# Order of a step in the attention heads: values between the two halves of the scores, projection behind both

## The chip, the core and the metric

The kernel runs on one core of one Trainium2 chip. A core has TensorE (matrix products; "PE" in the profile, its weight loads "PEld"), VectorE ("DVE"), ScalarE ("ACT"), GpSimd ("POOL") and SyncE ("SP"), which here issues all DMA transfers of the stage. Each engine has its own instruction stream and takes it in order; they are ordered against each other by semaphores that this kernel sets by hand. The metric is the device time of one execution in microseconds; lower is better.

## The reference

One layer of a hybrid diffusion backbone over 2048 sample tokens (with 256 cached context tokens) and 128 prompt tokens, width 1024: adaLN modulation, a pooling mixer beside differential attention with 6 heads, then a mixture of 16 experts. What matters here is the attention (sample group; q and k of the sample are also turned by an axial rope):

```python
p, q, k, v = project_mixer_inputs(h, w_in, q_norm_g, k_norm_g)   # q, k: RMS-normed, two parts of 64 per head
s = jnp.einsum('bqhnd,bkhnd->bnhqk', q, k).astype(jnp.float32) * (1.0 / math.sqrt(HEAD_DIM))
a = jax.nn.softmax(s, axis=-1)
a = a[:, 0] - lam * a[:, 1]
attn = jnp.einsum('bhqk,bkhv->bqhv', a.astype(v.dtype), v)
attn = (rms_norm(attn, subln_g) * (1.0 - lam_i)).reshape(B, T, ATTN_WIDTH)
```

So per head there are two score matrices over 2304 keys ("halves" c = 0 and c = 1 below), a softmax of each, their weighted difference, and one product with the values.

## The kernel before

Stages run one after the other: conditioning, pooling, **heads**, output, selection, experts. The change is in the heads alone (`stage_heads`, lines 552 to 1221, with `Slot`, `kinds`, `Event` and `run_steps` above it).

The stage is a pipeline of steps (h, i): h = 0 to 6 passes over i = 0 to 16 tiles of 128 tokens (16 is the prompt). A step of pass h does four things. It **projects** tile i for head h (`project`: 24 matmuls of 128x384, h < 6; each fp32 operand is split in a high and a low part, hence three products per block of 128). It finishes the **keys and queries** of the tile projected a step before (`kq`): squares and mean on VectorE, power -0.5 on GpSimd (L1062), scaling on VectorE (L1125), rotation on GpSimd (L1034 to L1048), high part on ScalarE (L980, L981), low part on GpSimd (L1057), six transposes on TensorE (`turn_kq`, L910 and L917), copies out of PSUM on VectorE (L1159, L1163), and the queries go to DRAM. It is the **front** of head h-1 for query tile i: scores of both halves (`scores`, ten matmuls each, L821), maxima on VectorE (`maximum` L1098, `negate`), exponentials with their sums on ScalarE (`exps` L969). It is the **back** of tile i-1: the coefficient from the sums (`coefficient`, L1076 to L1081), five mixes of the two halves on VectorE (`mix`, L1091), 18 blocks turned on TensorE (`turn`, L838) in five groups, copied out of PSUM by ScalarE (three groups, L957) or VectorE (two, `copy_turned`, L1113), and multiplied with the values (`weighted`, L856). The result of the back is scaled, normed, turned and saved (`out`) in the step after. Pass 0 has no front and back, pass 6 no projection; only these two halves of work are left in them.

Beside that the weights of the next head are split in 12 **pieces** (`pieces`: steps 3 to 14 of passes 0 to 4): ScalarE rounds a piece (L1009), VectorE subtracts (L1188). In step 2 the cached keys of the head are split and turned (`turn_past`). SyncE loads the next tile of h (1 MB), the queries' tile, a table, and saves.

The order inside a step is written out by hand for each engine, in its `body`. TensorE's is:

```python
scores(s, 0); project(s, range(KD)); turn_past(s); turn_kq(s); turn_out(s); scores(s, 1); attention_back(s)
```

PSUM has eight banks: five for scores (`ps_s`), two for transposes (`ps_t`), and one (`ps_m`) that the projection and the product with the values share.

Of the kernel before, what the change touches and what calls it, by code (L numbers as in the profile page):

```python
# [466 lines left out]
class Slot:  # L467
# [3 lines left out]
    def __init__(self, h, i, j=None, odd=0, first=None):  # L471
        self.h, self.j, self.odd, self.first = h, j, odd, first
        self.i = i if j is None else first + 2 * j + odd
        ref = i if j is None else first + odd
        self.par = ref % 2
        self.prev_par = 1 - self.par if ref else 0
        self.zero = j is None and i == 0
        self.front, self.back, self.qkv, self.kq, self.out = kinds(h, ref)


def kinds(h, i):

    front = None if h < 1 or h > H else ("prompt" if i == NS else "sample")
    out = back_of(h, i - 1) if i else back_of(h - 1, NS)
    return front, back_of(h, i), h < H and h >= 0, (h < H if i else 1 <= h <= H), out


def back_of(h, i):

    if i:  # L490
        return None if h < 1 or h > H else "sample"
    return "prompt" if 2 <= h <= H + 1 else None


def all_steps():
    return [(h, i) for h in range(H + 1) for i in range(NT)] + [(H + 1, 0), (H + 1, 1)]


class Event:
# [14 lines left out]
    def before(self, s):  # L514
        if s.j is None:
            return self.start[(s.h, s.i)]
        base = self.start[(s.h, s.first)]
        odd_step, even_step = self.per[(s.h, s.first)], self.per[(s.h, s.first + 1)]
        base += odd_step if s.odd else 0
        return base + (odd_step + even_step) * s.j if odd_step + even_step else base  # L520

    def wait(self, eng, s, k=0):
# [5 lines left out]
        else:  # L528
            assert self.start[(s.h, s.first)] + (self.per[(s.h, s.first)] if s.odd else 0) + k > 0
# [10 lines left out]
def run_steps(eng, h, body):  # L540

    first = PIECES_FROM + (2 if h == 1 else 0)
# [9 lines left out]
def stage_heads(nc, g, io, outs):  # L552
# [7 lines left out]
    with ExitStack() as ctx:  # L560
# [63 lines left out]
        def on_front(n_s, n_p):  # L624
            return lambda h, i, front, back, qkv, kq, out: {"sample": n_s, "prompt": n_p, None: 0}[front]

        def on_back(n_s, n_p):
            return lambda h, i, front, back, qkv, kq, out: {"sample": n_s, "prompt": n_p, None: 0}[back]

        def on_qkv(n):  # L630
            return lambda h, i, front, back, qkv, kq, out: n if qkv else 0

        def on_kq(n):
            return lambda h, i, front, back, qkv, kq, out: n if kq else 0

        def on_out(n):
            return lambda h, i, front, back, qkv, kq, out: n if out else 0

# [10 lines left out]
            event(n, on_out(1)) for n in ("o_done", "o_sq_done", "oms_done", "orr_done", "on_done", "oT_ready", "o_hi", "o_lo"))  # L649
        cat_saved = [event(f"cat_saved{q}", on_out(16), q) for q in range(2)]  # L650
# [5 lines left out]
        sq_done, sq_sum, ms_done, r4_done = (event(n, on_qkv(1)) for n in ("sq_done", "sq_sum", "ms4_done", "r4_done"))  # L656
        qkn_done, cos_done, rot_done, lo_done = (event(n, on_kq(1)) for n in ("qkn_done", "cos_done", "rot_done", "qk_lo"))
        sin_done, hi_done, kq_ready, kq_copied = (event(n, on_kq(2)) for n in ("sin_done", "qk_hi", "kq_ready", "kq_copied"))
        qT_saved = [event(f"qT_saved{q}", lambda h, i, f, b, qkv, kq, out: 16 if kq and i else 0, q) for q in range(2)]
# [26 lines left out]
        def _(sp):  # L686
            def loads(t, prior):
# [52 lines left out]

            for n, name in enumerate(("lambda_q1", "lambda_k1", "lambda_q2", "lambda_k2")):
# [5 lines left out]

            def save_out(s):

                o_lo.wait(sp, s, 1)  # L750
                if s.zero:
                    tile, head = NS - 1, s.h - 2
                elif s.j is None and s.i == 1:
                    tile, head = (NS, s.h - 2) if s.out == "prompt" else (0, s.h - 1)
                else:
                    tile, head = s.i - 2, s.h - 1
                sp.dma_start(g.cat[bass.ds(tile, 1), :, 2 + head].rearrange("o p l c -> (o p) l c"),
                             cat[:, s.par].bitcast(F32)).then_inc(cat_saved[s.par].sem, 16)

            def body(s):  # L760
# [18 lines left out]
                if s.kq and not s.zero:  # L779
                    kq_copied.wait(sp, s, 1)  # L780
                    sp.dma_start(qT_dram[s.h % 2, bass.ds(s.i - 1, 1)].rearrange("o p c -> (o p) c"),
                                 qT_out[:, s.par].bitcast(F32)).then_inc(qT_saved[s.par].sem, 16)
                if s.out:
                    save_out(s)

            for h in range(H + 1):
                run_steps(sp, h, body)
            save_out(Slot(H + 1, 0))
            save_out(Slot(H + 1, 1))
            for ev in cat_saved + qT_saved:  # L790
                sp.wait_ge(ev.sem, ev.total)
            sp.wait_ge(ctx_saved, 32 * H)

        @block.tensor
        def _(pe):
            def scores(s, c):
                head = s.h - 1
                if c == 0:
# [26 lines left out]
            def turn(s, n):  # L825
# [4 lines left out]
                if n == 0:  # L830
                    kq_copied.wait(pe, s, 2 if s.kq else 0)
                    aT_dve.wait(pe, s)
                    aT_act.wait(pe, s)
                    o_lo.wait(pe, s, 1 if s.out else 0)
# [6 lines left out]
            def weighted(s, n):  # L841
# [7 lines left out]
                if n == 0:  # L849
                    qk_copied.wait(pe, s, 1 if s.qkv else 0)  # L850
                    v_copied.wait(pe, s, 1 if s.qkv else 0)
                    o_done.wait(pe, s, 1 if s.out else 0)
# [19 lines left out]
            def project(s, ks):  # L872
                if ks[0] == 0:
# [4 lines left out]
                    qk_copied.wait(pe, s)  # L878
                    v_copied.wait(pe, s)
                    o_done.wait(pe, s, 1 if s.out else 0)  # L880
                for k in ks:
                    for a, b in ((0, 0), (0, 1), (1, 0)):
                        mm = nc.tensor.matmul(ps_m[:, 0:W3], hT[:, s.par, a, k, :], w[:, s.h % 2, b, k, :],  # L883
# [4 lines left out]
            def turn_past(s):  # L888
                pe.wait_ge(past_hi, s.h + 1)
                pe.wait_ge(past_lo, s.h + 1)  # L890
                kq_copied.wait(pe, s)
                o_lo.wait(pe, s)
                aT_dve.wait(pe, s)
                aT_act.wait(pe, s)
# [4 lines left out]
                mm.then_inc(past_ready, 1)  # L899

            def turn_kq(s):
# [4 lines left out]
                aT_dve.wait(pe, s)  # L906
                aT_act.wait(pe, s)
# [6 lines left out]
                if s.j is None and s.i == 2 and s.h < H:  # L914
                    pe.wait_ge(past_copied, s.h + 1)
# [5 lines left out]
            def turn_out(s):  # L921

                on_done.wait(pe, s, 1)
                kq_copied.wait(pe, s)
                o_lo.wait(pe, s)
                aT_dve.wait(pe, s)
                aT_act.wait(pe, s)
# [1157 lines left out]
```

## Time and profile before

| | us |
|---|---|
| median of 3 runs (3899.11 to 3906.19) | 3903.11 |
| profiled execution, own time | 3910.01 |
| its span | 3908.3 |
| TensorE busy in the span (86%) | 3378.6 |
| VectorE busy (63%) | 2455.1 |
| ScalarE busy (38%) | 1489.6 |
| GpSimd busy (16%) | 628.1 |

The first projection starts at 298.79 us, the last step of the heads ends at about 2171 us. "Busy" counts the instructions' own time. A number in brackets behind a row of a timeline is the time that the engine sat idle before it, with what ended it. TensorE's matmuls overlap: the time of one ends after the next has started, so the distance between starts is what an instruction occupies.

### The profile page before, as it was taken

The page shows a single profiled execution, that of the slowest core. Times are in us where ns is not written, and L with a number is a line of the kernel's source. Part 1 is how long each engine was busy: PE and PEld are TensorE (multiplying, and loading weights), DVE is VectorE, ACT ScalarE, POOL GpSimd, SP SyncE. Part 2 cuts the span into 40 slices and gives each one's busy share as a digit, 9 for nine tenths or more (in the row PEclk, how much of TensorE's full clock was granted, in tenths as well). Part 3 has the DMA queues.
Part 4 walks back from the last instruction along what each step waited for, and adds up shares of the span by engine and source line. Part 5 has one row for each costly group of instructions (what it writes and reads, how often), then busy time and mean ns, then how long its engine had stood idle before and what let it go on. Part 6 is the DMA issues. An engine that isn't in the chain of part 4 may idle for free. (4 is left out here: it accounts for less than half of the span.)

```text
span 3908.3 us, 69872 instructions
## 1 busy us (share of the span) xinstructions
PE 3378.6 (86%) x23249; PEld 3064.5 (78%) x23249; DVE 2455.1 (63%) x4447; ACT 1489.6 (38%) x2946; POOL 628.1 (16%) x851
## 2 busy tenths in 40 slices
PE   7916799899899899899777499369999999999997
PEld 3416688888888888888666388269999999999997
DVE  3443488888888888888767344445555555555553
ACT  2201255455455455455444111034333344343442
POOL 0004322222222222222100000000010100101000
PEclk9958899999999999999887799579999999999998
DMA  7635533333433433333100454055556655566553
GB/s 291 253 125 199 176 119 112 133 116 118 136 109 115 137 118 116 118 114 115 33 23 19 155 188 188 11 185 174 173 178 191 192 176 173 175 193 187 181 173 88
DMA packets 346828, 564.64 MB, mean 144 GB/s; under 512 B 21462, under 2 KB 259542, under 8 KB 329048
## 3 DMA queue, kind: packets, MB, share of 16 engines
q1 hardware_dynamic: 336476, 527.56, 39.5%
q0 software_dynamic: 10240, 35.66, 4.2%
q8 instruction: 62, 1.02, 0.1%
q14 instruction: 50, 0.41, 0.0%
HBM read 461.39 MB, written 101.76 MB: 144 GB/s over the span
## 5 line engine op out<-in xcount | busy, mean ns | idle before, releaser
L1798 PE MATMUL ps_gu<-xT,e_w 128*128 128x272 f32 x6144 | 789.2, 290 | 5.9 <-DVE xT L1945 5.7
L1798 PEld LDWEIGHTS ps_gu<-xT,e_w 128*128 128x128 f32 x6144 | 779.5, 189 | 9.7 <-issue 9.5
L1940 DVE TENSOR_TENSOR e_w<-e_raw,e_w 128x2048 fp32r<-128x2048 f32 x192 | 439.9, 2292 | 336.9 <-ACT e_w L1865 336.9
L969 ACT ACTIVATE e<-ps_s,negm 128x1024 f32<-128x1024 f32 (+1 forms) x576 | 512.0, 899 | 75.5 <-DVE negm L1106 74.3
L1098 DVE TENSOR_REDUCE mx<-ps_s 128x1 f32<-128x1024 f32 (+2 forms) x588 | 524.9, 935 | 20.2 <-PE ps_s L821 18.8
L883 PE MATMUL ps_m<-w,hT 128*128 128x384 f32 x2448 | 461.1, 344 | 51.1 <-DVE w L1216 48.4
L821 PE MATMUL ps_s<-kT,qT 128*128 128x512 f32 (+1 forms) x1920 | 483.4, 401 | 19.9 <-ACT e L969 16.4
L856 PE MATMUL ps_m<-v,aT 128*128 128x128 f32 x3456 | 461.5, 279 | 30.5 <-ACT aT L957 29.8
L883 PEld LDWEIGHTS ps_m<-w,hT 128*128 128x128 f32 x2448 | 438.7, 195 | 52.6 <-issue 52.2
L856 PEld LDWEIGHTS ps_m<-v,aT 128*128 128x128 f32 x3456 | 418.1, 192 | 51.7 <-issue 36.8
L821 PEld LDWEIGHTS ps_s<-kT,qT 128*128 128x128 f32 x1920 | 372.8, 203 | 95.3 <-issue 17.4
L1817 PE MATMUL ps_gu<-hid,e_w 128*128 128x272 f32 x3072 | 417.6, 292 | 0.0
L1865 ACT CAST e_w<-e_raw 128x2048 fp32r<-128x2048 f32 x192 | 365.5, 1903 | 93.5 <-DMA e_raw<-w_gate 90.6
L1817 PEld LDWEIGHTS ps_gu<-hid,e_w 128*128 128x128 f32 x3072 | 393.0, 188 | 2.1
L1091 DVE SCALAR_TENSOR_TENSOR e<-e,coef 128x512 f32<-128x512 f32 (+1 forms) x480 | 317.6, 695 | 3.4
L838 PE MATMUL ps_t<-ident,e 128*128 128x128 f32 x1728 | 267.5, 284 | 50.9 <-DVE e L1091 43.4
L957 ACT COPY aT<-ps_t 128x512 f32<-128x512 f32 (+1 forms) x294 | 162.5, 581 | 340.1 <-PE ps_t L838 339.7
L1062 POOL TENSOR_TENSOR r<-ms,nhalf 128x4 f32<-128x4 f32 x102 | 103.9, 1019 | 1122.8 <-DVE ms L1199 1122.8
L838 PEld LDWEIGHTS ps_t<-ident,e 128*128 128x128 f32 x1728 | 207.6, 147 | 66.6 <-DVE e L1091 58.2
L1374 PE MATMUL ps_y<-wo,cat_o 128*128 128x512 f32 x816 | 197.2, 398 | 43.9 <-DMA w_router_sb<-w_router 43.1
L1374 PEld LDWEIGHTS ps_y<-wo,cat_o 128*128 128x128 f32 x816 | 153.0, 191 | 75.8 <-DMA w_router_sb<-w_router 43.3
L980 ACT CAST parts<-rot 128x256 fp32r<-128x256 f32 x102 | 41.4, 406 | 409.3 <-POOL rot L1048 409.3
(218 smaller groups left out, 3363.3 us busy)
## 6 DMA issues: line engine op xcount, KB each, us to landing
hT<-hT_d SPq DMA_DIRECT2D x102, 1024.0 KB, 5.1
e_raw<-w_gate SPq DMA_DIRECT2D x64, 1024.0 KB, 5.1
e_raw<-w_up SPq DMA_DIRECT2D x64, 1024.0 KB, 5.1
e_raw<-w_down SPq DMA_DIRECT2D x64, 1024.0 KB, 5.7
tab<-tabs_d SPq DMA_DIRECT2D x102, 256.0 KB, 2.7
slab<-w_ada SPq DMA_DIRECT2D x12, 2048.0 KB, 11.5
qT_d<-qT_out SPq DMA_DIRECT2D x96, 256.0 KB, 2.0
qT<-qT_d SPq DMA_DIRECT2D x96, 256.0 KB, 5.0
```

The source lines that it names most:

```text
L821: mm = nc.tensor.matmul(ps_s[:, at + x - lo:at + y - lo], lhs, keys, start=(half == 0), stop=(half == 1))
L838: mm = nc.tensor.transpose(ps_t[:, n % 2, m * P:m * P + P], src[:, b * P:b * P + P], g.ident[:])
L856: mm = nc.tensor.matmul(ps_m[:, 0:P], aT[:, n % 2, m * P:m * P + P], vals, start=(b == 0), stop=(b == last))
L883: mm = nc.tensor.matmul(ps_m[:, 0:W3], hT[:, s.par, a, k, :], w[:, s.h % 2, b, k, :], start=(k == 0 and a + b == 0), stop=(k == KD - 1 and ...
L969: nc.scalar.activation(out, src, ACT.Exp, bias=negm[:, s.par, c:c + 1], scale=HD ** -0.5, accum_out=acc).then_inc(exp_done.sem, 1)
L1091: nc.vector.scalar_tensor_tensor(a, b, coef[:], a, ALU.mult, ALU.add).then_inc(mixed.sem, 1)
L1098: nc.vector.tensor_reduce(mx[:, c, n:n + 1], ps_s[:, at:at + hi - lo], AX, ALU.max).then_inc(mx_part.sem, 1)
L1374: mm = nc.tensor.matmul(ps_y[:, par, half, :], cat[:, par, k, a, :], w[:, b, k, 512 * half:512 * half + 512], start=(k == 0 and a + b == 0 ...
L1798: mm = nc.tensor.matmul(ps_gu[:, 2 * (s % 2) + f, 0:SLOTS], w_view(s, a)[:, k, f * P:f * P + P], xT[:, b, k, :], start=(k == 0 and a + b = ...
L1817: mm = nc.tensor.matmul(ps_gu[:, 2 * (d % 2) + f, 0:SLOTS], w_view(s, a)[:, k, f * P:f * P + P], hid[:, b, k, :], start=(k == 0 and a + b ...
L1865: nc.scalar.copy(w[:, s % RING, 0, :], raw[:, s % RAW, :]).then_inc(w_hi, 1)
L1940: nc.vector.tensor_tensor(w[:, s % RING, 1, :], raw[:, s % RAW, :], w[:, s % RING, 0, :].bitcast(F32), ALU.subtract).then_inc(w_lo, 1)
```

## The change

It changes the order of work in a step and what belongs to which step. TensorE's order becomes scores of half 0, turns and values of the tile before, scores of half 1, four eighths of the projection, turn of keys and queries, three eighths, turn of the output, one eighth. The finishing of the output moves into the same step as its back, so the step (7, 1) goes away, and squares and power for keys move from the end of a step into the next one. VectorE, ScalarE and GpSimd get new orders; ScalarE's copy of the projected tile and the weight piece come last. Tile 0's first scores wait for the last copies of the projection. In pass 0 a separate order (`first_pass`) is used: the keys of tile i-2 are turned within the projection of tile i, and the projection writes alternately to two banks of `ps_s`, unused in that pass, in place of `ps_m`. SyncE saves queries and output of the step before, and loads the table last. Helpers such as `squares_kq`, `normal_kq`, `split_kq`, `copy_projected`, `rotate` hold the same instructions as before. The core of the diff (of the bodies of ScalarE, GpSimd and VectorE, in this order, the new lines only):

```diff
-    first = PIECES_FROM + (2 if h == 1 else 0)
+    first = PIECES_FROM + (2 if h <= 1 else 0)
...
                     sp.dma_start(qT[:, t.par].bitcast(F32),
                                  qT_dram[(t.h - 1) % 2, bass.ds(t.i, 1)].rearrange("o p c -> (o p) c")
                                  ).then_inc(qT_in[t.par].sem, 16)
-                if t.qkv:
-
-                    if prior is not None:
-                        if t.zero:
-                            return
-                        cos_done.wait(sp, prior, 1 if prior.kq else 0)
-                        sin_done.wait(sp, prior, 2 if prior.kq else 0)
-                    load_tab(t)
...
                     t = Slot(s.h, s.i + 1) if s.i < NS else Slot(s.h + 1, 0)
+                p = previous(s)
                 loads(t, s)
+                if p is not None and p.kq and not p.zero:
+                    save_q(p)
+                if p is not None and p.back:
+                    save_out(p)
...
-                if s.out:
-                    save_out(s)
+                if t.qkv and not t.zero:
+                    cos_done.wait(sp, s, 1 if s.kq else 0)
+                    sin_done.wait(sp, s, 2 if s.kq else 0)
+                    load_tab(t)
 
...
+        def projected(s):
+
+            return ps_m[:, 0:W3] if s.h else ps_s[:, 512 * s.par:512 * s.par + W3]
 
...
+                        qk_copied.wait(pe, s)
+                        v_copied.wait(pe, s)
...
                         pe.wait_ge(w_hi, PIECES * (s.h + 1))
                         pe.wait_ge(w_lo, PIECES * (s.h + 1))
-                    qk_copied.wait(pe, s)
-                    v_copied.wait(pe, s)
-                    o_done.wait(pe, s, 1 if s.out else 0)
+                    free = s if s.h else previous(s)
+                    if free is not None:
+                        qk_copied.wait(pe, free)
+                        v_copied.wait(pe, free)
+                    o_done.wait(pe, s, 1 if s.back else 0)
...
+            def first_pass(s):
+
+                p = previous(s)
+                project(s, range(6))
+                if s.j is None and s.i == 2:
+                    turn_past(s, p)
+                if p is not None and p.kq:
+                    turn_kq(p)
+                project(s, range(6, KD))
 
             def body(s):
                 if s.front:
                     scores(s, 0)
+                if s.back:
+                    attention_back(s)
+                if s.front:
+                    scores(s, 1)
                 if s.qkv:
-                    project(s, range(KD))
+                    project(s, range(4))
                 if s.j is None and s.i == 2 and s.h < H:
-                    turn_past(s)
+                    turn_past(s, s)
                 if s.kq:
                     turn_kq(s)
-                if s.out:
+                if s.qkv:
+                    project(s, range(4, 7))
+                if s.back:
                     turn_out(s)
-                if s.front:
-                    scores(s, 1)
-                if s.back:
-                    attention_back(s)
-
-            for h in range(H + 1):
+                if s.qkv:
+                    project(s, range(7, KD))
+
...
+            def first_pass(s):
+
+                if s.j is None and s.i == 2:
+                    split_past(s)
+                copy_projected(s)
+                if s.kq:
+                    split_kq(s)
+                if pieces(s):
+                    split_piece(s)
+
...
             def body(s):
...
+                if s.back:
+                    for n in range(act_copies(s)):
+                        copy_turned(s, n)
                 if s.front:
                     exps(s, 0)
...
                 if s.back:
...
+                    square_out(s)
+                if s.kq:
+                    split_kq(s)
+                if s.j is None and s.i == 2 and s.h < H:
+                    split_past(s)
                 if s.front:
                     exps(s, 1)
+                if s.qkv:
+                    copy_projected(s)
+                if pieces(s):
+                    split_piece(s)
 
...
+            def first_pass(s):
+
+                p = previous(s)
+                if s.kq:
+                    rsqrt_kq(s)
+                if p is not None and p.kq:
+                    low_kq(p)
+                if s.kq:
+                    rotate(s)
+
             def body(s):
                 if s.kq:
...
+                    rsqrt_kq(s)
+                    rotate(s)
+                    low_kq(s)
+                if s.back:
                     oms_done.wait(pool, s, 1)
                     on_done.wait(pool, s)
                     nc.gpsimd.tensor_tensor(orr[:], oms[:], g.nhalf[:, 0:1], ALU.pow).then_inc(orr_done.sem, 1)
...
+
...
+            def first_pass(s):
+
+                p = previous(s)
+                if s.kq:
+                    squares_kq(s)
+                    normal_kq(s)
+                if s.j is None and s.i == 2:
+                    past_low(s)
+                if p is not None and p.kq:
+                    copy_kq(p)
+                if pieces(s):
+                    split_piece(s)
+
...
             def body(s):
...
+                if s.back:
+                    coefficient(s)
+                    mix(s, 0)
+                if s.back == "sample":
+                    mix(s, 1)
                 if s.front:
                     maximum(s, 0, 0)
...
+                if s.back == "sample":
+                    mix(s, 2)
                 if s.front:
                     for n in range(1, len(groups_of(s.front))):
                         maximum(s, 0, n)
                     negate(s, 0)
...
                 if s.back == "sample":
                     mix(s, 3)
                     mix(s, 4)
+                if s.kq:
+                    squares_kq(s)
+                if s.back == "sample":
                     for n in range(ACT_COPIES, 5):
                         copy_turned(s, n)
+                if s.kq:
+                    normal_kq(s)
+                if s.back:
+                    evacuate(s)
+                if s.front:
+                    maximum(s, 1, 0)
+                if s.back:
+                    mean_square(s)
+                if s.front:
+                    for n in range(1, len(groups_of(s.front))):
+                        maximum(s, 1, n)
+                    negate(s, 1)
+                if s.back:
+                    normal_out(s)
+                if s.j is None and s.i == 2 and s.h < H:
+                    past_low(s)
+                if s.kq:
+                    copy_kq(s)
                 if pieces(s):
...
+                    split_piece(s)
+                if s.back:
+                    split_out(s)
 
             dve.wait_ge(lam_loaded, 16 * 5)
             pairs = parts[:, :, 0, :].rearrange("p (a b) d -> p a b d", b=2)
...
```

## Rows read from the trace of the kernel before

**Rows 1.** Windows by stage: stretch, length, busy us (x instructions) per engine, clock, DMA
```profile
298.79:449.06 150.27, 102.86 (x509) 96.81 (x509) 44.62 (x114) 21.17 (x79) 65.56 (x98) 0.87 0.52 181
1079.92:1286.05 206.13, 190.00 (x1262) 173.18 (x1262) 177.78 (x386) 105.39 (x266) 55.19 (x85) 1.00 0.33 114
1286.05:1366.55 80.50, 71.39 (x463) 64.82 (x463) 64.29 (x149) 36.66 (x96) 23.02 (x36) 0.98 0.44 144
1652.72:1854.63 201.91, 188.19 (x1260) 173.24 (x1260) 173.75 (x374) 102.67 (x254) 55.15 (x85) 1.00 0.33 116
1932.80:2137.31 204.51, 158.35 (x900) 140.06 (x900) 144.24 (x302) 90.61 (x204) 6.50 (x12) 0.81 0.07 22
```
**Rows 2.** Timeline of VectorE, two steps: start us, us, engine, line, operation, tiles, [idle before]
```profile
949.54 0.34 DVE L1168 TENSOR_SCALAR cat_h<-ps_t,sg 128x128 fp32r<-128x128 f32 x1
...
950.18 1.41 DVE L1091 SCALAR_TENSOR_TENSOR e<-e,coef 128x512 f32<-128x512 f32 x2
...
951.50 2.68 DVE L1098 TENSOR_REDUCE mx<-ps_s 128x1 f32<-128x1024 f32 x3
...
954.48 1.14 DVE L1091 SCALAR_TENSOR_TENSOR e<-e,coef 128x512 f32<-128x512 f32 x2
...
956.06 0.69 DVE L1113 COPY aT<-ps_t 128x512 f32<-128x512 f32 x1 [0.44 <-PE ps_t L838]
...
957.51 0.41 DVE L1188 TENSOR_TENSOR w<-w_raw,w  x1
...
957.85 0.42 DVE L1194 TENSOR_TENSOR qk<-qk 128x256 f32<-128x256 f32 x1
...
958.75 0.17 DVE L1199 TENSOR_SCALAR ms<-sq 128x4 f32<-128x4 f32 x1
...
1900.35 0.16 DVE L1076 TENSOR_REDUCE l<-l 128x2 f32<-128x6 f32 x1
...
1901.00 0.75 DVE L1091 SCALAR_TENSOR_TENSOR e<-e,coef 128x512 f32<-128x512 f32 x1
```
**Rows 3.** Timeline of TensorE, steady step and last pass
```profile
931.02 0.65 PE L910 MATMUL ps_t<-ident,parts 128*128 128x128 f32 x4 [0.60 <-POOL parts L1057]
...
931.73 0.27 PE L928 MATMUL ps_t<-ident,on 128*128 128x128 f32 x1
...
943.54 4.36 PE L883 MATMUL ps_m<-w,hT 128*128 128x384 f32 x24
...
1910.92 1.50 PE L856 MATMUL ps_m<-v,aT 128*128 128x128 f32 x12
...
1912.17 2.33 PE L821 MATMUL ps_s<-kT,qT 128*128 128x512 f32 x10
```
**Rows 4.** Timeline of ScalarE, a step of the first pass
```profile
346.98 0.40 ACT L980 CAST parts<-rot 128x256 fp32r<-128x256 f32 x1 [7.51 <-POOL rot L1048]
...
347.49 0.36 ACT L994 COPY qk<-ps_m 128x256 f32<-128x256 f32 x1
...
347.91 0.41 ACT L1009 CAST w<-w_raw  x1
```
**Rows 5.** Page, costliest groups: the exponentials; busy us, mean ns of one
```profile
L969 ACT ACTIVATE e<-ps_s,negm 128x1024 f32<-128x1024 f32 (+1 forms) x576 | 512.0, 899 | 75.5 <-DVE negm L1106 74.3
```
**Rows 6.** Timeline of GpSimd and VectorE together
```profile
826.77 0.73 POOL L1057 TENSOR_TENSOR parts<-rot,parts 128x256 fp32r<-128x256 f32 x1
826.78 0.74 DVE L1081 SCALAR_TENSOR_TENSOR coef<-l,rl,neglam 128x1 f32<-128x1 f32 x1
```
**Rows 7.** Line 1081 over all steps: duration ns min/median/max, first and last start
```profile
L1081 DVE SCALAR_TENSOR_TENSOR coef<-l,rl,neglam x102: 219/487/740, 469.6 to 2163.5; 128x1 f32<-128x1 f32 x102
```
**Rows 8.** Timeline of the first pass: squares, rotation's end, last projection
```profile
306.25 0.42 DVE L1194 TENSOR_TENSOR qk<-qk 128x256 f32<-128x256 f32 x1 [7.61 <-ACT qk L994]
...
310.70 0.72 POOL L1048 TENSOR_TENSOR rot<-cosp,sinp 128x256 f32<-128x256 f32 x1
...
437.21 5.98 PE L883 MATMUL ps_m<-w,hT 128*128 128x384 f32 x24
```

More of the change, by code:

```diff
@@ L477, in __init__, with previous @@
         self.zero = j is None and i == 0
-        self.front, self.back, self.qkv, self.kq, self.out = kinds(h, ref)
+        self.front, self.back, self.qkv, self.kq = kinds(h, ref)
 def kinds(h, i):
     front = None if h < 1 or h > H else ("prompt" if i == NS else "sample")
-    out = back_of(h, i - 1) if i else back_of(h - 1, NS)
-    return front, back_of(h, i), h < H and h >= 0, (h < H if i else 1 <= h <= H), out
-def back_of(h, i):
     if i:
-        return None if h < 1 or h > H else "sample"
-    return "prompt" if 2 <= h <= H + 1 else None
+        back = None if h < 1 or h > H else "sample"
+    else:
+        back = "prompt" if h >= 2 else None
+    return front, back, h < H, (h < H if i else 1 <= h <= H)
+def previous(s):
+    if s.j is not None:
+        return Slot(s.h, None, s.j, s.odd - 1, s.first)
+    if s.i:
+        return Slot(s.h, s.i - 1)
+    return Slot(s.h - 1, NS) if s.h else None
 def all_steps():
-    return [(h, i) for h in range(H + 1) for i in range(NT)] + [(H + 1, 0), (H + 1, 1)]
+    return [(h, i) for h in range(H + 1) for i in range(NT)] + [(H + 1, 0)]
 class Event:
@@ L528, in wait @@
         else:
-            assert self.start[(s.h, s.first)] + (self.per[(s.h, s.first)] if s.odd else 0) + k > 0
+            assert self.start[(s.h, s.first + s.odd)] + k > 0
             eng.wait_ge(self.sem, value)
@@ L746, in _ @@
             loads(Slot(0, 0), None)
[L748 to L758, printed above, removed]
+            load_tab(Slot(0, 0))
             def body(s):
@@ L905, in turn_kq @@
                 o_lo.wait(pe, s)
[L906 to L907 removed]
+                aT_dve.wait(pe, s, dve_copies(s))
+                aT_act.wait(pe, s, act_copies(s))
                 for c in range(2):
@@ new lines, in copy_projected @@
+            def copy_projected(s):
+                qkv_ready.wait(act, s, 1)
+                if s.kq:
+                    qkn_done.wait(act, s, 1)
+                nc.scalar.copy(qk[:].rearrange("p j d -> p (j d)"), projected(s)[:, 0:2 * P]).then_inc(qk_copied.sem, 1)
+                if s.j is None and s.i == NS:
+                    dst = vp[:, s.h % 2, :]
+                    if s.h >= 2:
+                        act.wait_ge(ctx_saved, 32 * (s.h - 1))
+                        pv_part.wait(act, s)
+                else:
+                    dst = v[:, s.h % 2, bass.ds(NPAST + s.i, 1), :].rearrange("p o c -> p (o c)")
+                nc.scalar.copy(dst, projected(s)[:, 2 * P:3 * P]).then_inc(v_copied.sem, 1)
@@ new lines, in rotate, with halves @@
+            def rotate(s):
+                qkn_done.wait(pool, s, 1)
+                tab_in[s.prev_par].wait(pool, s, 0)
+                t = tab[:, s.prev_par]
+                nc.gpsimd.tensor_tensor(cosp[:], qkn[:], t[:, 0], ALU.mult).then_inc(cos_done.sem, 1)
+                def halves(x, b):
+                    return x.rearrange("p j (a b c) -> p (j a) b c", a=2, b=2)[:, :, b, :]
+                for b in range(2):
+                    nc.gpsimd.tensor_tensor(halves(sinp[:], b), halves(qkn[:], 1 - b), halves(t[:, 1], b),
+                                            ALU.mult).then_inc(sin_done.sem, 1)
+                cos_done.wait(pool, s, 1)
+                sin_done.wait(pool, s, 2)
+                hi_done.wait(pool, s)
+                lo_done.wait(pool, s)
+                if not s.zero and s.h:
+                    pool.wait_ge(ctx_saved, 32 * s.h)
+                nc.gpsimd.tensor_tensor(rot[:], cosp[:], sinp[:], ALU.add).then_inc(rot_done.sem, 1)
@@ L1173, in body @@
-                if s.back == "sample":
-                    mix(s, 1)
-                    mix(s, 2)
-                if s.front:
-                    for n in range(len(groups_of(s.front))):
-                        maximum(s, 1, n)
-                    negate(s, 1)
                 if s.back == "sample":
```

314 lines of the change are left out of this document (143 added, 171 removed).

## The prediction

> **What bounds the kernel now.** I read the page's busy shares by slice first, then the windows by stage, then the timeline of single steps, then single lines. The diff touches only the head stage, from the first projection (298.79) to about 2182 us of a span of 3908.3; what comes before and after is left alone, and the page's own chain of waits lies in the experts behind it, so it says nothing here. The head stage has three regimes [rows 1]. In the first pass (head 0 is only projected) TensorE is busy 102.9 of 150.3 us, at a granted clock of 0.87: it waits, and part of its work runs at the lower of its two levels. In a steady step of heads 1 to 4 TensorE is busy 190.0 of 206.1 us over 12 steps (17.18 us a step) at 1.00, VectorE 177.8: both are near their limit. Head 5's pass carries no weight pieces: 16.83 us a step. The last pass has no projection: 17.04 us a step, TensorE only 158.4 of 204.5 busy and its clock 0.81.
>
> What a reader should see: two engines are nearly co-critical, the order in which each takes its work decides, and every engine here takes its instructions in program order. So the change is priced by laying the new order of a step with measured durations and following the longest cycle.
>
> **The steady step, laid out.** Time 0 is VectorE's start of the coefficient of step s. Coefficient: 0.65 until the first mix (1900.35 to 1901.00) [rows 2]. Two mixes take 1.32 (950.18 to 951.50); three maxima and the negation 2.98 (951.50 to 954.48). The new order runs coefficient, mixes 0 and 1, maxima of the first half with mix 2 among them, mix 3, mix 4: 0.65 + 1.32 + 2.98 + 0.66 brings the start of mix 3 to 5.61, and mixes 3 and 4 take 1.14: 6.75. Behind them stand now the squares of the keys (957.85 to 958.92, 1.07: 7.85) and only then the copy of the fourth group (0.69: 8.55), though its blocks were turned about 7.1. TensorE's last two groups of values wait for that copy: 12 matmuls, 1.25 until the next instruction (1910.92 to 1912.17) [rows 3], with 0.1 of latency: 9.9. Scores of the second half: 2.33, 12.2. Then the whole projection, 24 matmuls, 4.36, with the turns of keys and output inside it, 0.71 [rows 3]: 17.3. In the kernel before, projection ran ahead of the second half while VectorE reduced the first, so it was cover for the maxima; now it stands behind everything VectorE must do first.
>
> **What waits for its end.** In ScalarE's new order the copy of the projected tile and, behind it, the rounding of the weight piece come last. The tile's copy cannot start before the projection's end at 17.3: two copies 0.42 (347.49 to 347.91) and the piece 0.41 [rows 4]: 18.15. VectorE's own half of the piece waits for it (0.34, 957.51 to 957.85) and stands ahead of the split of the output (0.64, 949.54 to 950.18) and of the next coefficient: 18.15 + 0.1 + 0.34 + 0.64 = 19.2. Before, the piece came between transposes and exponentials and VectorE's subtraction followed without idle time (no bracket in the row at 957.51). Queued behind the new wait: the output's split, the next coefficient, all five mixes, the maxima; TensorE's next turn waits for those, about 1.3 us after its scores. I take 19.3 with a share of the loop's branch, against 17.18: +2.1 for each of 48 steps (12 each in heads 1 to 4), **+103 us**. Bounds: if the copies never waited for the squares, 18.6 (+68); if the clock falls in the waits, as below, +165.
>
> Head 5 has no piece. The output's turn comes three matmuls before the projection's end, at 12.2 + 0.65 + 21/24 x 4.36 = 16.7; with latency and the split's 0.64, 17.6. The exponentials of the second half end no later: scores start 9.9, first group ready about 1.2 later, 2.98 of maxima, three exponentials of 0.90 [rows 5]: 16.9. +0.8 for 12 steps: **+9**.
>
> Turns between heads: the five intervals from tile 15 to step 3 took 80.5 (third row) [rows 1]. Laid the same way I get 17.6 + 15.3 + 14.9 + 17.6 + 19.8 = 85: the prompt's step is short in scores but its keys go through the whole rotation before their turn, and at step 2 VectorE's low half of the cached keys now comes after the second maxima, and TensorE waits for it and for its copy. The new wait of tile 0's scores for the last projected copies costs some 0.4 of it. +4.5 each; other turns vary by 1 to 2, and in head 1's first step the second half of the scores no longer stands behind the projection, a gain of a few us. I take **+12** for all (0 to +25).
>
> The last pass loses its clock-cooling wait for the output's turn ahead of the second half: laid out, the cycle is 16.6 plus some cold work, against 17.04. But its prompt step now holds a full tile. **+3** (-8 to +20).
>
> **First pass.** Before, TensorE turns the keys of the previous tile straight behind a projection and waits there for their rotation. With the turn one step on, and two banks, the rotation is hidden. From the first projection to the end of the last (437.21 + 5.98 [rows 8]) it took 144.4, about 8.6 a step. What is late next is again the weight piece: squares start 306.25, rotation ends 310.70 + 0.72, 5.17 later [rows 8]; the low half (0.73 on GpSimd [rows 6]) now stands in the middle where 0.54 was idle: 5.4. ScalarE's two splits 0.51 (346.98 to 347.49), piece 0.41 [rows 4], VectorE's half 0.34 and latency: 6.7, before VectorE may take the next squares. With a loop branch every second step 7.0, for 12 steps. The four others go at TensorE's own 5.4 (4.36 + 0.65 + waits), the first at 7, the cached keys 1: 114. **-31**. Bounds: -57 (all at TensorE's 5.0), -12 (8.5 a step). DMA does not take over: the pass moved at 181 GB/s with a share of 0.52 [rows 1]; in 117 us that is a share of 0.67. The table's load has moved behind the queries' save in SyncE's queue; it is issued over 5 us ahead of its use.
>
> **A port.** The coefficient took 0.74 in the row where GpSimd's subtraction ran from 826.77 to 827.50, and ended with it (826.78 + 0.74 = 827.52); over all steps it took 0.219 at least and 0.487 in the median [rows 6, 7]. In the new order it starts when GpSimd is idle, so I have used the undisturbed 0.65 for the group. The Trainium skill, GPSIMD Engine Reference, Key points, says that GpSimd shares its SBUF interfaces with VectorE and contends with instructions that have two SBUF inputs. By that rule the trace agrees (0.22 against 0.74); without it the median would stay and 0.27 would come on top of each step, some +20 us in all.
>
> **Sum.** 103 + 9 + 12 + 3 - 31 = +96. The profiled execution took 3910.0 (span 3908.3), 7 above the median of 3903.1; 3910 + 96 - 7 = **3999 us**.
>
> **Rivals.** (A) The above. (B) The piece costs nothing, because the loop has slack I don't see: its rows had no idle time before. Then the 48 steps go at 17.6, 82 us less: 3917, still slower. Against it: the order of the queues leaves no way around, only the durations could be wrong. (C) The waits between the engines close up and the step falls toward TensorE's own work, 190.0/12 = 15.8 busy, say 16.0: -57 in the 48 steps, -10 in head 5, and the first pass -40: 3796, the other side. For it: TensorE was idle 1.3 us a step and that wait for turned copies is spread by the new order. Against: it needs the chain above to be over 3 us shorter; it decides once the piece's end is less than 15.9 after the coefficient. (D) The clock: in the last pass, where TensorE's waits were longest, the granted clock is 0.81 [rows 1]. In a piece step TensorE would be busy 80%, with waits of about 1.3 us at two places. If that brings the lower level (1.2 GHz) for turns and the first values, about 1.3 us come on top of each of 48 steps: 4061.
>
> **How the numbers follow.** A 0.70, with a range of its own of 3955 to 4045 (bounds of the pieces and the first pass); B 0.10, C 0.07, D 0.13. The range 3925 to 4062 leaves out C, part of B and the tail of D. Slower by over 0.2% (what a measurement can tell from no change): A, D and nearly all of B, 0.90; within 0.2%: 0.02; faster: 0.08.
>
> **What would show it.** Right: in heads 1 to 4 VectorE's subtraction of the piece idle before itself on ScalarE's piece for 1.5 to 3 us in each step, 48 times, and head 5's steps 1.5 us shorter than theirs; steps of 19.3 and 17.6; the coefficient at 0.22; the first pass some 30 us shorter with steps near 7; the clock near 1.00 there. Wrong: no wait before the piece (B), steps under 17 in head 4 (C), a clock well under 1 in heads 1 to 4 (D). If first-pass steps are 5.4, the piece's loop there was misread and 20 us are given back.

## The result, and the profile after

The changed kernel took 4045.17 us (median of 4 runs, 4039.08 to 4049.70) against 3903.86 of the kernel before on the same chip: a ratio of 1.0363, 95% interval 1.0344 to 1.0381. It is slower, as forecast, by 141 us; the forecast of 3999 was 46 us short of it. The profiled execution has a span of 4037.4, 129.1 more than before.

The same windows by stage, of the changed kernel: from the first projection to head 1's first scores, tiles 3 to 15 of head 3, the turn from head 3 to head 4, tiles 3 to 15 of head 5, the same of the last pass. Columns are stretch, length, busy us of TensorE, its weight loads, VectorE, ScalarE and GpSimd, granted clock, DMA share and GB/s.

```profile
298.51:422.92 124.41, 92.38 (x508) 85.71 (x508) 51.95 (x110) 22.57 (x79) 64.32 (x96) 0.94 0.63 217
1125.68:1360.34 234.66, 204.62 (x1270) 185.13 (x1268) 175.69 (x386) 108.87 (x266) 54.86 (x84) 0.95 0.31 102
1360.34:1451.16 90.82, 73.18 (x454) 64.78 (x455) 63.34 (x149) 37.56 (x95) 22.82 (x35) 0.94 0.38 123
1776.14:1988.18 212.04, 192.62 (x1262) 173.52 (x1261) 171.12 (x374) 105.04 (x253) 54.81 (x84) 1.00 0.35 112
2067.56:2266.54 198.98, 156.07 (x900) 133.42 (x899) 144.36 (x300) 90.96 (x204) 6.60 (x12) 0.87 0.07 23
```

Against [rows 1] the first pass is 26 shorter, twelve steps of head 3 are 28.5 longer (19.55 each for 17.18), the turn is 10.3 longer, head 5's twelve are 10.1 longer (17.67 for 16.83) and the last pass's twelve 5.5 shorter. VectorE's busy time is within 3 us of before in the four stretches behind the first pass: the order changed, not the work, and what is longer there is waiting. In the first pass it is 7.3 us more (51.95 for 44.62), though the work is the same; the port's paragraph below says why.

The first wait, in the timeline of VectorE and ScalarE at the end of a step of head 2 (start, us, line, operation, idle time before it and what ended it):

```profile
895.12 0.37 ACT L1017 COPY qk<-ps_m 128x256 f32<-128x256 f32 x1 [0.20 <-PE ps_m L894]
...
895.54 0.42 ACT L1030 CAST w<-w_raw  x1
...
896.24 0.42 DVE L1221 TENSOR_TENSOR w<-w_raw,w  x1 [2.46 <-ACT w L1030]
896.59 0.34 DVE L1245 TENSOR_SCALAR cat_h<-ps_t,sg 128x128 fp32r<-128x128 f32 x1
...
897.23 0.15 DVE L1142 TENSOR_REDUCE l<-l 128x2 f32<-128x6 f32 x1
```

This is the forecast chain, link by link: the projected tile's copy starts when TensorE ends the projection, the weight piece follows it, VectorE has stood idle 2.46 us for the piece, and the output's split and the next coefficient come behind. The list of waits counts it over heads 1 to 4 (who, for whom, us in total, times, longest):

```profile
DVE w L1221 <- ACT w L1030: 119.0, 48, 2.6
PE ps_t L847 <- DVE e L1157: 117.1, 81, 2.4
```

48 times, as there are pieces; and TensorE in turn waits for the first mixes. After that wait its clock is low in some steps: the eight transposes below took 1.95 us, at a granted clock of 0.51 over just this stretch, where the step before took 1.32 for them and others 1.09.

```profile
879.72 1.95 PE L847 MATMUL ps_t<-ident,e 128*128 128x128 f32 x8 [2.33 <-DVE e L1157]
```

The second wait was not forecast. It stands once at each turn to a new head, in the timeline of SyncE, ScalarE and TensorE:

```profile
739.82 0.34 SPq L693 DMA_DIRECT2D hT<-hT_d  x1
739.83 0.37 ACT L1017 COPY qk<-ps_m 128x256 f32<-128x256 f32 x1 [3.43 <-PE ps_m L894]
...
740.27 0.37 SPq L705 DMA_DIRECT2D qT<-qT_d  x1
...
747.10 3.71 PE L830 MATMUL ps_s<-kT,qT 128*128 128x512 f32 x10 [7.30 <-DMA qT<-qT_d]
```

SyncE takes its work in order too. At a turn the load of the projection's next input must wait for the end of the last projection (same buffer). In the old order that end came early in the step; now the projection stands last, so the input's load is issued at 739.82, the same moment as ScalarE's copy, and the queries of the next head, which were ready long before, only behind it. They land near 747, TensorE idles 7.30, and its scores start with the clock partly low (0.60 over their stretch; they take 3.71, where the same ten took 2.31 at 1.00 in the run below). The wait has two parts. The queries are issued only now, and they take 6.8 us from issue to landing behind the input's 1 MB (6.0 to 6.8 at the four turns); at the one turn where no input is loaded ahead of them, in the run with the queries' load first, they took 3.2.

### The profile page after: what moved, and what is told of

Read it like the earlier page. It is cut to its first block and busy times, and to the rows that moved or that the text cites. A ratio compares the mean times of both kernels' runs of the same rounds, so it can differ in the third digit from the quotient of the medians.

```text
span 4037.4 us, 69507 instructions
## 1 busy us (share of the span) xinstructions
PE 3436.5 (85%) x23249; PEld 3092.5 (77%) x23249; DVE 2446.9 (61%) x4447; ACT 1511.9 (37%) x2946; POOL 625.9 (16%) x851
## 5 line engine op out<-in xcount | busy, mean ns | idle before, releaser
L1164 DVE TENSOR_REDUCE mx<-ps_s 128x1 f32<-128x1024 f32 (+2 forms) x588 | 533.0, 938 | 92.7 <-PE ps_s L830 92.6
L865 PE MATMUL ps_m<-v,aT 128*128 128x128 f32 x3456 | 498.2, 293 | 38.0 <-ACT aT L981 23.7
L865 PEld LDWEIGHTS ps_m<-v,aT 128*128 128x128 f32 x3456 | 449.4, 205 | 74.4 <-issue 32.6
L847 PE MATMUL ps_t<-ident,e 128*128 128x128 f32 x1728 | 290.4, 296 | 139.1 <-DVE e L1157 138.8
L894 PE MATMUL ps_m<-w,hT 128*128 128x384 f32 x2040 | 402.5, 344 | 1.8 <-DVE o L1229 1.8
L894 PEld LDWEIGHTS ps_m<-w,hT 128*128 128x128 f32 x2040 | 345.6, 189 | 5.1 <-issue 2.4
L1991 ACT CAST hid<-e_h 128x544 fp32r<-128x544 f32 x64 | 41.5, 648 | 316.6 <-DVE e_h L2087 316.6
```

Source lines behind the costliest of these rows:

```text
L847: mm = nc.tensor.transpose(ps_t[:, n % 2, m * P:m * P + P], src[:, b * P:b * P + P], g.ident[:])
L865: mm = nc.tensor.matmul(ps_m[:, 0:P], aT[:, n % 2, m * P:m * P + P], vals, start=(b == 0), stop=(b == last))
L894: mm = nc.tensor.matmul(projected(s), hT[:, s.par, a, k, :], w[:, s.h % 2, b, k, :], start=(k == 0 and a + b == 0), stop=(k == KD - 1 and ...
L1164: nc.vector.tensor_reduce(mx[:, c, n:n + 1], ps_s[:, at:at + hi - lo], AX, ALU.max).then_inc(mx_part.sem, 1)
```

## Experiments

In the comparisons below each kernel ran beside the kernel before, whose median was 3904.1 to 3904.6. "Step" is the mean distance between two coefficients over tiles 3 to 15 of a head.

**The piece early.** In ScalarE's order of a step:

```diff
+                if pieces(s):
+                    split_piece(s)
                 if s.front:
                     exps(s, 1)
                 if s.qkv:
                     copy_projected(s)
-                if pieces(s):
-                    split_piece(s)
```

> The changed kernel, with one move: ScalarE rounds the weight piece ahead of the exponentials of the second half instead of behind the copy of the projected tile. Theory (the piece behind the projection's end sets the step of heads 1 to 4): those 48 steps fall from 19.55 to the 17.7 that head 5, without pieces, shows; 48 x 1.85 = 89 less, about 3955; VectorE no longer waits 2.5 us before its half of the piece and the clock there returns to 1.00. Rival (the longer projection tail or the clock sets these steps, the wait for the piece only takes slack that another wait would take): the steps stay above 19, time within 20 us of 4045.

Measured 3951.27 (3950.38 to 3954.70), 94 less. The window over tiles 3 to 15 of head 3:

```profile
1080.11:1291.32 211.21, 191.81 (x1262) 173.52 (x1261) 175.14 (x385) 108.28 (x265) 54.77 (x84) 1.00 0.34 112
```

17.60 a step for 19.55, 1.95 us less by one moved instruction, and the clock from 0.95 to 1.00. Heads 1 to 4 now run like head 5 (17.67). VectorE's wait for the piece has gone from the list. A shorter wait has come in its place, for the turned output: 0.53 to 0.65 in each of the 48 steps, where the changed kernel had none. The list of waits has it over heads 1 to 4 and the first steps of head 5:

```profile
DVE cat_h L1245 <- PE ps_t L937: 45.5, 68, 0.9
```

That is no more than a quarter of the 2.5 that the piece took, so the rival fails.

**The queries' load first.** In SyncE's loads for a head's first tile:

```diff
-                if t.qkv:
+                if t.qkv and not t.zero:
                     load_hT()
                 if t.front == "sample":
...
                     sp.dma_start(qT[:, t.par].bitcast(F32), ...
+                if t.qkv and t.zero:
+                    load_hT()
```

> The changed kernel, with one move: at the turn to a new head SyncE issues the load of the first tile's queries ahead of the load of the projection's input, which has to wait for the end of the last projection. Theory (that queue order makes the first scores of a head wait 7 us for the queries): the five intervals from the prompt's coefficient to tile 0's go from 22.4 to about 15; 5 x 7.5 = 37 less, about 4008. Rival (the scores would wait anyway, for the keys' and the values' copies or the transfer itself): under 10 us less, with another releaser named for the same idle time.

Measured 4010.60 (4008.81 to 4021.39), 35 less. The scores at the turn now wait for something else, and for less:

```profile
742.85 0.37 ACT L1021 COPY qk<-ps_m 128x256 f32<-128x256 f32 x1 [3.45 <-PE ps_m L898]
...
743.12 0.27 ACT L1029 COPY vp<-ps_m 128x128 f32<-128x128 f32 x1
...
743.67 2.31 PE L834 MATMUL ps_s<-kT,qT 128*128 128x512 f32 x10 [0.86 <-ACT vp L1029]
```

That 0.86 is the change's new wait of the first scores for the projection's last copies. The four turns to heads 2 to 5 took 15.3 to 15.4 from the prompt's coefficient to tile 0's, where they had taken 21.8 to 22.7. The turn to head 6 was 14.5 already: no projection input is loaded there. So the turns themselves gave four times 7.0 or 7.1, 28 us, where the theory had five times 7.5; the rest of the 35 is not traced, and is of the size by which single executions of either kernel differ (11 to 13 us).

**Both.**

> Both moves together. Theory: two separate costs, so they add: 89 + 37 = 126 less than 4045, 3919, still slower than before by some 16 because of steps of 17.7 against 16.8 to 17.2, less 26 in the first pass. Rival (the two share one cause, TensorE's cold clock behind long waits): clearly less than the sum, 3950 or above; or clearly more, if the clock recovers everywhere: below 3900.

Measured 3918.11 (3915.20 to 3919.99), ratio 1.0033 (1.0022 to 1.0045). The costs add: 94 + 35 = 129, and 127 are gone. In the profiled executions what is left over before is the step of 17.6 (30 us over heads 1 to 5) and 11 us at the five turns, against 26 less in the first pass and 5 less in head 1's first steps and the last pass.

**Copies ahead of the squares.** Beside both moves, VectorE's order:

```diff
-                if s.kq:
-                    squares_kq(s)
                 if s.back == "sample":
                     for n in range(ACT_COPIES, 5):
                         copy_turned(s, n)
                 if s.kq:
+                    squares_kq(s)
                     normal_kq(s)
```

> Both moves, and VectorE copies the fourth and fifth group of turned blocks ahead of the squares of the keys instead of behind them. Theory (the copies wait for the squares, and with them the last values, the second half and the projection): the steps of heads 1 to 5 get shorter by about 0.6, from 17.7 to 17.1; 75 x 0.6 = 45 less than both moves, about 3875. Rival (GpSimd's chain of power, rotation and low half, which starts from the squares, becomes the late one when the squares move back by 1 us): no gain or a loss, with TensorE idle before the keys' turn.

Measured 4033.37 (4030.10 to 4039.90): 115 more than with both moves, where 45 less was expected. The step is 18.9, which by the traces makes 78 us; another 37 lie at the five turns. The rival held, and more. Timeline of VectorE, GpSimd and TensorE in one step:

```profile
864.16 1.01 POOL L1084 TENSOR_TENSOR r<-ms,nhalf 128x4 f32<-128x4 f32 x1 [12.71 <-DVE ms L1193]
865.21 0.42 DVE L1199 TENSOR_TENSOR qkn<-qk,r 128x256 f32<-128x256 f32 x1 [1.12 <-POOL r L1084]
...
867.44 0.73 POOL L1104 TENSOR_TENSOR rot<-cosp,sinp 128x256 f32<-128x256 f32 x1
...
868.76 0.73 POOL L1110 TENSOR_TENSOR parts<-rot,parts 128x256 fp32r<-128x256 f32 x1 [0.59 <-ACT parts L1008]
...
869.59 0.63 PE L926 MATMUL ps_t<-ident,parts 128*128 128x128 f32 x4 [1.28 <-ACT parts L1009]
```

VectorE stands 1.12 for GpSimd's power, which the copies used to cover. Measured from the coefficient, in head 3, the squares start 2.0 later than with both moves (the copies ahead of them wait for their blocks too), and power, rotation and low half are each 2.0 later with them. The keys' turn had 0.7 to spare, so it comes 1.3 later, and with it the output's turn, VectorE's split of it and the next coefficient, each by 1.3: that is the longer step. The second half's scores did start 0.6 earlier, as forecast, but nobody could use it. So the squares' place in the change is right, and my 0.65 for them was no gain to be had.

**The first pass alone.** The kernel before with the new first pass and nothing else of the change (in TensorE's part):

```diff
+            def first_pass(s):
+                p = previous(s)
+                project(s, range(6))
...
+                if p is not None and p.kq:
+                    turn_kq(p)
+                project(s, range(6, KD))
...
+            run_steps(pe, 0, first_pass)
+            turn_kq(Slot(0, NS))
+            for h in range(1, H + 1):
                 run_steps(pe, h, body)
```

> The kernel before with the new first pass alone (keys turned one step on, two banks); the steps of heads 1 to 6 keep their old order. Theory (the first pass gives what it does in the changed kernel, by itself): 26 less, about 3878, steps of 7.4 in that pass while pieces are split. Rival (part of that gain comes from the changed step of head 1, or the first pass heats or delays something behind it): under 15 less.

Measured 3881.30 (3880.99 to 3887.33), ratio 0.9941 (0.9924 to 0.9957): 23 less. This part of the change is a gain on its own (23.6 of it in the pass, by the trace); the loss is in the new order of a step, which the turns between heads share.

**Its piece early.**

```diff
                 nc.scalar.copy(dst, projected(s)[:, 2 * P:3 * P]).then_inc(v_copied.sem, 1)
+                if pieces(s):
+                    ...
                 if s.kq:
                     rot_done.wait(act, s, 1)
...
-                if pieces(s):
-                    ...
```

> The same, and in the first pass ScalarE rounds the weight piece ahead of the splits of keys and queries, behind which it waits for the rotation. Theory (the loop squares, power, rotation, split, piece, VectorE's half of the piece sets 12 of its steps): they go from 7.4 to about 5.5, 20 less, about 3858. Rival (the load of the projection's input, 1 MB a step, or the rotation itself, sets them): under 8 less, with TensorE's idle time put down to the load or to the low part of the keys.

Measured 3867.88 (3866.80 to 3870.69), ratio 0.9908 (0.9892 to 0.9925): 13 less than without, the best kernel of this study. Neither side is fully right. One step of that pass, TensorE, ScalarE and VectorE:

```profile
346.67 0.65 PE L951 MATMUL ps_t<-ident,parts 128*128 128x128 f32 x4 [1.02 <-POOL parts L1148]
...
347.30 1.32 PE L924 MATMUL ps_s<-w,hT 128*128 128x384 f32 x6
...
348.78 0.37 ACT L1076 COPY qk<-ps_s 128x256 f32<-128x256 f32 x1 [5.25 <-PE ps_s L924]
...
349.21 0.42 ACT L1085 CAST w<-w_raw  x1
...
349.92 0.42 DVE L1343 TENSOR_TENSOR w<-w_raw,w  x1 [1.43 <-ACT w L1085]
350.24 3.39 PE L924 MATMUL ps_s<-w,hT 128*128 128x384 f32 x18 [1.62 <-DMA hT<-hT_d]
350.26 0.42 DVE L1348 TENSOR_TENSOR qk<-qk 128x256 f32<-128x256 f32 x1
```

Its keys' turns stand at 340.17, 346.67, 353.47, 359.93 and 366.44 in the timeline: 6.5 a step, not the 5.5 of the theory. The piece's old loop, over the rotation, was the longest. The one behind it is 1 us shorter and still holds the piece: the keys' low half on GpSimd releases the keys' turn, behind the turn stand the last two eighths of the projection, behind these the tile's copy and the piece on ScalarE, and VectorE waits 1.43 for the piece before it takes the next squares, from which the power and the next low half start. The input's transfer adds a wait of up to 1.62 for TensorE; in the step shown it moved the next turn of the keys by 0.1 at most.

**The same in the changed kernel.**

> The changed kernel with the piece early and the queries' load first (3918), and the piece of the first pass early too. Theory: the same 20 less as between the two kernels with the first pass alone, about 3898. Rival: as there.

Measured 3904.78 (3899.76 to 3913.25), 13 less than with both moves, the same as in the pair above.

**The output turned early.** In TensorE's order:

```diff
-                    project(s, range(4, 7))
+                    project(s, range(4, 5))
                 if s.back:
                     turn_out(s)
                 if s.qkv:
-                    project(s, range(7, KD))
+                    project(s, range(5, KD))
```

> The changed kernel with the piece early and the queries' load first (3918), and TensorE turns the output after five of the projection's eight blocks instead of seven. Theory (without the piece the output's turn, behind seven eighths of the projection, is what VectorE and with it the next coefficient wait for, the exponentials of the second half being next 0.35 later): steps of heads 1 to 5 from 17.6 to about 17.25, 75 x 0.35 = 26 less, about 3892. Rival (the exponentials' end sets the coefficient already): under 8 less, with VectorE idle before the coefficient.

Measured 3888.83 (3885.20 to 3894.16), 29 less, ratio 0.9957 (0.9941 to 0.9974). The steps are 17.2 and, in head 5, 17.3. VectorE's wait for the turned output went from 0.56 and 0.63 (every second step) to 0.20:

```profile
865.36 0.35 DVE L1249 TENSOR_SCALAR cat_h<-ps_t,sg 128x128 fp32r<-128x128 f32 x1 [0.20 <-PE ps_t L941]
```

Without a piece, then, it was the output's turn behind seven eighths of the projection that closed the cycle, as laid out for head 5.

**All four moves.**

> The changed kernel with all four moves: piece early in the steps and in the first pass, queries' load first, output turned after five eighths of the projection. Theory (separate costs): 3889 less 13, about 3876, a little above the old step order with the new first pass and its early piece (3868), since the steps of heads 1 to 4 are 17.2 against 17.1 there, of head 5 17.3 against 16.8, and of the last pass 16.6 against 16.8. Rival (the moves share a wait): above 3885.

Measured 3880.55 (3876.82 to 3881.35), ratio 0.9936 (0.9919 to 0.9953). The new order of a step, mended in three places, comes to 17.2 and loses to the old one (17.1 in heads 1 to 4, 16.8 in head 5) by 13 us in all. In the profiled executions 10 of that are these steps and 6 the five turns between heads; head 1's first steps give 4 back.

## Why the prediction was right, and where it was short

By its own steps, with the profiled executions' coefficients as marks (lengths over all heads, where [rows 1] show one):

| term | forecast | measured |
|---|---|---|
| 48 steps with pieces | +103 (19.3 a step) | +114.7 (19.54) |
| head 5, 12 steps | +9 (17.6) | +10.1 (17.67) |
| five turns between heads | +12 | +40.0 |
| head 1's first steps | in the +12 | -4.0 |
| first pass | -31 | -26.1 |
| last pass | +3 | -1.7 |
| sum | +96 | +133 |

The span grew by 129; the missing -4 lie behind the last coefficient.

The cause that the forecast gave was right, and the time lies in the stated range (3925 to 4062). That it does is in part the width that rival D gave it: the range for cause A alone ended at 4045, where the result is, and 28 of the 46 us that are missing come from a wait that was in no term.

- **The piece.** The mechanism was right to the link, and shown by moving one instruction: 94 us. The size was short by 0.25 a step. Measured from the start of the coefficient's group, in head 3, the projection ends at 17.2 (laid out: 17.3) and the piece on ScalarE at 18.1 (18.15). What was too small stands behind these. VectorE starts 0.25 after ScalarE's end, where I had 0.1. And every second step is 0.45 longer than its neighbour (19.76 for 19.31), where the loop turns back and VectorE stands idle for nothing that the profile shows; that makes 0.22 on average, where I had 0.1. The clock hardly had a part, though it was 0.95: the three of head 3's twelve steps whose transposes were slow (1.96 for 1.09) took 19.26 to 19.31, like the others of their kind, and two with slow first values 19.57 and 19.63. In head 3 and in head 5, at a clock of 0.95 and 1.00, the second half's scores start at the same 9.48 behind the coefficient.
- **Head 5** held to 0.07 a step, and the early turn of the output confirms which link closes it.
- **The turns** were the step that failed: +12 for +40. Of "17.6 + 15.3 + 14.9 + 17.6 + 19.8" the second interval was 14.7, the third 22.4 instead of 14.9, the others 17.2, 17.2 and 19.5. I had laid the engines' orders and not SyncE's. I looked at its queue for the table's load, but not at the wait in front of the first load of a head, which is for the end of the very projection that the change moves to the end of the step. One move in that queue gave 35 us back and left 15.3. With both moves the turns and head 1's first steps together took 7.5 us more than before, against the +12 of the forecast: only the queue was missing from it.
- **The first pass** was laid with the right loop, squares to piece. Steps were 7.4 where I had 7.0, which is the difference of 5. From the squares to the rotation's end they took 5.6 to 5.9 where I had 5.4, and that is the port, below. Two projections with a partly low clock (5.97 and 6.00 instead of 4.43) stand in steps of 7.86 and 7.82, 0.2 to 0.5 longer than the others, so they explain 1 us of the 5 at most. My 5.4 for a step without the piece's loop was too low as well: with that loop out of the way 6.5 was measured.
- **The last pass** gained: 16.58 a step against the 16.6 laid out, 17.04 before, at a clock of 0.87 for 0.81; the prompt's full tile took 3.8 of it back.
- **The port.** The coefficient took 0.219 to 0.221 in all 102 steps, where it had 0.487 in the median [rows 7]:

```profile
L1147 DVE SCALAR_TENSOR_TENSOR coef<-l,rl,neglam x102: 219/219/221, 438.3 to 2296.6; 128x1 f32<-128x1 f32 x102
```

GpSimd is idle at that point of the new step, and the coefficient is never held up. The Trainium skill, GPSIMD Engine Reference, Key points, states that GpSimd and VectorE contend for their SBUF interfaces when VectorE's instruction has two SBUF inputs; this 0.219 against 0.740 agrees with it. The traces say more. In the kernel before, 78 of the 102 coefficients took longer than 0.24, each began while an instruction of GpSimd (low half or rotation) was running, and each ended 0.012 to 0.018 behind that instruction's end: the short instruction is held, it doesn't run slower.

  What I missed is that the change lays the same trap in its own first pass. There GpSimd takes the low half of the tile before straight behind the power, beside VectorE's scaling, which has two operands in SBUF as well:

```profile
340.72 0.71 POOL L1106 TENSOR_TENSOR parts<-rot,parts 128x256 fp32r<-128x256 f32 x1
340.86 0.86 DVE L1195 TENSOR_TENSOR qkn<-qk,r 128x256 f32<-128x256 f32 x1 [1.21 <-POOL r L1080]
...
341.80 0.73 POOL L1086 TENSOR_TENSOR cosp<-qkn,tab 128x256 f32<-128x256 f32 x1 [0.36 <-DVE qkn L1195]
```

  In the kernel before, the same instruction took 0.43:

```profile
308.47 0.43 DVE L1125 TENSOR_TENSOR qkn<-qk,r 128x256 f32<-128x256 f32 x1 [1.13 <-POOL r L1062]
```

  The scaling took 0.84 to 0.96 in the 15 steps in which the two met, and ended 0.28 behind GpSimd's end in each; in the other 87 of its 102 it took 0.42 or 0.43, as in all 102 before. That is the 7 us of VectorE's busy time above. It lies in the loop: GpSimd waits 0.36 for it before the rotation, while its own low half had ended before. The forecast charged the low half with 0.2 a step there, and in the squares to the rotation's end 0.2 to 0.5 more was measured. No run took the two apart (the low half behind the rotation, say), so what that would give back is open.
- **Rivals.** B fell: the piece cost 94. C fell: the chain was as long as laid. D named 4061, nearer to the result than the forecast, but not for its reason: the clock did fall (0.95) and did slow transposes and first values, yet all that the steps took over the forecast is 0.25 x 48 = 12 us, hardly any of it by the clock; 28 of the shortfall are the turns and 5 the first pass.

## What to carry to other kernels

When an instruction is moved to the end of a step, look for everything that waits for its end in every queue, the DMA-issuing one too: here a weight piece that needs nothing of the projection, and a load of queries ready long before, each stood behind it for no reason but order, and cost 94 and 35 us. An independent instruction belongs ahead of a waiting one. When two engines are both about 90% busy, lay out the whole cycle before reordering: the projection between the halves of the scores had covered a reduction, and even with three moves to mend it the new order stayed 0.1 us a step behind the old one, and 0.5 in head 5. And when an instruction moves on GpSimd, look at which VectorE instruction with two operands in SBUF it will now run beside: the change freed one of them and caught another.

## What the runs showed of the hardware

Three things I had not expected. A mean clock of 0.95 in the steps of heads 1 to 4 cost almost nothing by itself, because most slow matmuls stood ahead of another wait; removing VectorE's wait for the piece brought the clock back to 1.00 at once. A VectorE instruction with two operands in SBUF that began beside a GpSimd instruction of 0.46 to 0.75 us ended a fixed time behind that one's end: 0.012 to 0.018 for a 128x1 one (78 cases in the kernel before), 0.28 for a 128x256 one (15 cases in the changed kernel); with GpSimd idle they took 0.219 to 0.221 and 0.42 to 0.43. And loads of 1 MB landed too late now and then (TensorE idle up to 1.62 for one, in the first pass with its piece early) at a DMA share of 0.71 and 249 GB/s: that load was issued at 343.58 and took 6.4 us to land, where the median was 5.0, so a share of the engines' time was free and the load was late all the same.
